# Seven input buffers, squares added to two chunks, and products of ones on PE in the first phase

**Profiler page.** How to read it: one execution, slowest core, us unless ns; L and a number is a source line. 1 busy time by engine, 2 the same in 40 slices (tenths; PEclk the granted TensorE clock), 3 DMA queues, 4 the chain that set the end, 5 groups by cost and what they waited for, 6 DMA issues and landing times.

```text
span 2775.8 us, 39413 instructions; the slowest of 8 cores (2756.2 to 2775.8 us)
## 1 busy us (share of the span) xinstructions
PE 2702.1 (97%) x15848; PEld 1389.4 (50%) x15848; DVE 1609.4 (58%) x2767; ACT 1054.6 (38%) x1739; POOL 383.3 (14%) x479
## 2 busy tenths in 40 slices
PE   5989999999999999999999999999998999999998
PEld 3445545445445555444445555555543555555444
DVE  4677266566676667576367325655666666664334
ACT  5333253434554444233223114343454544432112
POOL 1111102121111111021111110112111111010110
PEclk8999999999999999999999999999999999999999
DMA  7385638696657446455645743668766655345663
GB/s 178 55 99 68 82 40 103 107 139 101 119 99 94 63 63 91 62 76 72 81 61 69 96 62 46 86 120 125 104 109 115 84 65 63 48 61 117 78 87 84
DMA packets 408594, 241.00 MB, mean 87 GB/s; under 512 B 44958, under 2 KB 398654, under 8 KB 408380
## 3 DMA queue, kind: packets, MB, share of 16 engines
q0 software_dynamic: 365936, 181.70, 52.7%
q1 hardware_dynamic: 42044, 56.50, 6.4%
q10 hardware_dynamic: 432, 0.29, 0.1%
HBM read 392.20 MB, written 28.83 MB: 152 GB/s over the span
## 4 chain that ended last, share of the span: by engine, by line
PE 91%; DMA 4%; DVE 3%; ACT 1%; issue 0%; SPq 0%; DVEq 0%; POOL 0%; POOLq 0%; ACTq 0%
PE ps L570 90%; DMA ngs<-arena 2%; PE ps L575 1%; DVE hT L607 1%; DMA arena<-xin 1%; DMA fslot<-ffn_w 1%; DMA arena<-sg_in 0%; DVE xT L607 0%; ACT hT L590 0%; ACT arena L590 0%; DVE gb L597 0%; DMA cst<-consts 0%; DVE arena L607 0%; DVE arena L612 0%; DVE fth L607 0%
## 5 line engine op out<-in xcount | busy, mean ns | idle before, releaser
L570 PE MATMUL ps<-hT,fslot 128*128 128x512 bf16 (+1 forms) x7040 | 1355.4, 350 | 28.1 <-DVE hT L607 16.4
L570 PEld LDWEIGHTS ps<-hT,fslot 128*128 128x128 bf16 x7040 | 631.5, 99 | 697.0 <-DVE hT L607 36.4
L570 PE MATMUL ps<-gb,fslot 128*128 128x512 bf16 (+1 forms) x3376 | 645.3, 349 | 7.8 <-DVE gb L597 5.2
L590 ACT ACTIVATE fth<-ps 128x512 f32<-128x512 f32 (+1 forms) x440 | 231.9, 531 | 845.0 <-PE ps L570 808.9
L597 DVE TENSOR_TENSOR gb<-fth,ps 128x512 bf16<-128x512 f32 (+1 forms) x440 | 266.4, 606 | 469.2 <-PE ps L570 429.9
L627 POOL DMA_DIRECT2D fslot<-ffn_w x270 | 234.8, 871 | 1770.5 <-PE ps L570 1719.4
L570 PEld LDWEIGHTS ps<-gb,fslot 128*128 128x128 bf16 x3376 | 302.0, 98 | 322.0 <-DVE gb L597 6.7
L597 DVE TENSOR_TENSOR xT<-ps,xT 128x512 f32<-128x512 f32 (+1 forms) x576 | 325.3, 605 | 117.3 <-PE ps L570 116.5
L590 ACT ACTIVATE arena<-arena 128x256 bf16<-128x256 f32 (+4 forms) x445 | 213.4, 513 | 369.0 <-DVE arena L607 128.5
L590 ACT ACTIVATE arena<-ps 128x512 f32<-128x512 f32 (+7 forms) x383 | 193.2, 529 | 258.9 <-PE ps L570 216.3
L570 PE MATMUL ps<-hT,gslot 128*128 128x512 bf16 (+1 forms) x1440 | 286.0, 348 | 0.2 <-DVE xT L607 0.2
(11 more groups left out here) (62 smaller groups left out, 1214.5 us busy)
## 6 DMA issues: line engine op xcount, KB each, us to landing
fslot<-ffn_w POOLq DMA_DIRECT2D x234, 512.0 KB, 7.4
gslot<-gla_w_in POOLq DMA_DIRECT2D x32, 512.0 KB, 7.7
arena<-sg_in SPq DMA_DIRECT2D x64, 256.0 KB
ngs<-arena SPq DMA_DIRECT2D x64, 256.0 KB
fslot<-ffn_w POOLq DMA_DIRECT2D x36, 384.0 KB, 6.5
arena<-xin SPq DMA_DIRECT2D x17, 512.0 KB
y<-arena SPq DMA_DIRECT2D x17, 512.0 KB
gslot<-gla_w_in POOLq DMA_DIRECT2D x32, 256.0 KB, 6.9
```

Source lines behind the costliest of these rows:

```text
L570: return P.add("pe", lambda e: e.matmul(out, lhsT, rhs, start=start, stop=stop), reads=[lhsT, rhs], writes=[out], took=max(k, 128) / 2400. ...
L590: return P.add("act", lambda e: e.activation(out, in_, func, bias=bias, scale=scale), reads=reads, writes=[out], took=took)
```

**Timings so far.**

- time, median of 3 runs (range): 2776.28 us (2775.35 to 2779.18)
- profiled execution: time / span of the slowest core: 2777.36 us / 2775.8 us
- PE busy: 2702.1 us (97%), 15848 instructions
- DVE busy: 1609.4 us (58%)
- ACT busy: 1054.6 us (38%)
- DMA, mean over the span: 87 GB/s

**Computes.**

```python
def rmsnorm(x, g):
    xf = x.astype(jnp.float32)
    y = xf * lax.rsqrt(jnp.mean(xf * xf, axis=-1, keepdims=True) + EPS)
    return y.astype(x.dtype) * g

def swiglu(h, w1, w3, w2):
    return (jax.nn.silu(h @ w1) * (h @ w3)) @ w2

for i in range(DEPTH):                      # DEPTH 4, d = 1024, FFN width 2816
    h = rmsnorm(x, norm_mix[i])
    y = pool_mixer(h, ...) if i % 2 == 0 else gla_mixer(h, ...)
    x = x + y
    x = x + swiglu(rmsnorm(x, norm_ffn[i]), ffn_w1[i], ffn_w3[i], ffn_w2[i])
return rmsnorm(x, norm_final), ...          # and the new states
```

**Modification.** Input has seven buffers: the old three, and four in the part of `hT` that belongs to token tiles 2 and 3, which is not yet in use. All loads are asked for in order, seven ahead of the transposes. A paired norm now adds its squares twice on VectorE, eight chunks to four to two, so PE multiplies two chunks by ones, not four. `merge` gets `fill`: where, by its model, a step's first product would wait over 0.8 us for an operand, and the model's PE time is under 230 us, it issues products of ones with ones (128 columns) into a free bank, whose result nobody reads, for the wait less 0.4 us. The model's price of a bf16 addition on VectorE is halved, and the first constants move from ScalarE's DMA queue to SyncE's.

```diff
@@ -398,8 +398,9 @@
         return self.n - 1
 
 HOLD = 0.3
-
-def merge(P, banks, rings, counts, main, groups, slack, behind):
+EARLY = 230.0
+
+def merge(P, banks, rings, counts, main, groups, slack, behind, fill):
     qm = collections.deque(main)
     groups = collections.deque(groups)
     lanes = {}
@@ -413,6 +414,7 @@
         P.trial = P.work = P.stall = 0.0
         P.seen = (set(), set()) if cells else None
         step.fn()
+        P.trial_end = P.trial
         t, seen = max(P.trial, P.at["pe"] + (P.stall if P.stall > HOLD else 0.0)), P.seen
         P.trial = P.seen = None
         banks.back(m)
@@ -476,6 +478,11 @@
             pick = qm.popleft()
         else:
             lanes[pick.lane].popleft()
+        if fill is not None:
+            dry(pick, False)
+            wait = P.trial_end - P.at["pe"] - max(0.0, P.work - 0.3)
+            if P.work > 0.0 and wait > 0.8 and P.at["pe"] < EARLY:
+                fill(int((wait - 0.4) / 0.0563))
         pick.fn()
         have.update(pick.give)
 
@@ -594,8 +601,9 @@
             return 0.16 + n / 960.0
 
         def tt(eng, out, in0, in1, op):
+            fast = not any(P._is_psum(a) or a.dtype != BF16 for a in (out, in0, in1))
             return P.add(eng, lambda e: e.tensor_tensor(out, in0, in1, op), reads=[in0, in1], writes=[out],
-                         took=dve_us(many(out)))
+                         took=dve_us(many(out) * (0.5 if fast else 1.0)))
 
         def ts1(eng, out, in0, s1, op0):
             reads = [in0] + ([] if isinstance(s1, (int, float)) else [s1])
@@ -630,7 +638,7 @@
         def vcol(base, idx):
             return vecs[:, base + idx: base + idx + 1]
 
-        dma("act", cst[:, 0:128], consts_d[:, 0:128])
+        dma("sp", cst[:, 0:128], consts_d[:, 0:128])
         dma("act", vecs[:, :], vecs_d)
         dma("act", cst[:, 128:NCONST], consts_d[:, 128:NCONST])
         dma("pool", smk[:, :], scanm_d)
@@ -731,12 +739,14 @@
             def ones(cs):
                 for c in cs:
                     mm(got["b"][:, 0:n], onesb[:, :], hT[:, c, t0:t0 + n], start=(c == 0),
-                       stop=(c == (3 if pair else NCH - 1)))
+                       stop=(c == (1 if pair else NCH - 1)))
 
             def s2():
                 if pair:
                     lo, hi = hT[:, 0:4, t0:t0 + n], hT[:, 4:8, t0:t0 + n]
                     tt("dve", lo, lo, hi, ALU.add)
+                    lo, hi = hT[:, 0:2, t0:t0 + n], hT[:, 2:4, t0:t0 + n]
+                    tt("dve", lo, lo, hi, ALU.add)
                     return
                 got["b"] = banks.get()
                 ones(range(0, 4))
@@ -744,7 +754,7 @@
             def s3():
                 if pair:
                     got["b"] = banks.get()
-                ones(range(0, 4) if pair else range(4, 8))
+                ones(range(0, 2) if pair else range(4, 8))
                 rs = rstd[rsn.next() % 2 if lane == 0 else lane % 2]
                 act(rs[:, 0:n], got["b"][:, 0:n], AF.Ln, bias=EPS)
                 act(rs[:, 0:n], rs[:, 0:n], AF.Exp, scale=-0.5)
@@ -886,35 +896,33 @@
         USc = PA.f(128)
 
         IF = Area(PA.at)
-        iobuf = STG + [IF.f(1024)]
-
-        def input_steps(si):
-            t0, n = STS[si]
-            steps = []
-
-            def one(t):
-                io = iobuf[t % 3]
-
-                def load():
-                    dma("sp", io, xin[t * 128:(t + 1) * 128, :])
-
-                def turn():
+        hT_f = hT.bitcast(F32)
+        assert hT_f.name == hT.name
+        iobuf = ([a.rearrange("p (h n) -> p h n", h=2) for a in STG + [IF.f(1024)]]
+                 + [hT_f[:, 2 * i:2 * i + 2, 512:1024] for i in range(4)])
+
+        def input_steps():
+            order = list(range(NT // 128))
+
+            def load(k):
+                t = order[k]
+                return Step(lambda: dma("sp", iobuf[k % 7], xin[t * 128:(t + 1) * 128, :].rearrange("p (h n) -> p h n", h=2)),
+                            urgent=True)
+
+            def turn(k):
+                t, io = order[k], iobuf[k % 7]
+
+                def s():
                     for half in range(2):
                         pb = banks.get()
                         for cc in range(4):
-                            c = half * 4 + cc
-                            turn32(pb[:, cc * 128:(cc + 1) * 128], io[:, c * 128:(c + 1) * 128])
+                            turn32(pb[:, cc * 128:(cc + 1) * 128], io[:, half, cc * 128:(cc + 1) * 128])
                         cp("act", xT[:, half * 4:half * 4 + 4, t * 128:(t + 1) * 128],
                            pb[:, :].rearrange("p (c n) -> p c n", c=4))
                         banks.put(pb)
-                return Step(load, urgent=True), Step(turn)
-            pairs = [one(t) for t in range(t0 // 128, (t0 + n) // 128)]
-            steps += [p[0] for p in pairs[:2]]
-            for i, (_, turn) in enumerate(pairs):
-                if i + 2 < len(pairs):
-                    steps.append(pairs[i + 2][0])
-                steps.append(turn)
-            return steps
+                return Step(s)
+            first = [load(k) for k in range(7)]
+            return first, [[turn(k)] + ([load(k + 7)] if k + 7 < len(order) else []) for k in range(len(order))]
 
         def pool_mm_steps(j, t):
             t0, n = STS[t]
@@ -1514,20 +1522,27 @@
                 each = 6 + NCH + 4 + 8
                 p0, p1, p2 = ps[1:each + 1], ps[each + 1:2 * each + 1], ps[2 * each + 1:]
                 side[p].append(ps[0])
-                side[p] += input_steps(0) + p0[:6] + input_steps(1) + p1[:6]
-                more = [s for si in (2, 3) for s in input_steps(si)]
-                per = (len(more) + 7) // 8
+                loads, turns = input_steps()
+                a0, a1 = [[s for k in r for s in turns[k]] for r in (range(0, 4), range(4, 8))]
+                side[p] += loads + a0 + p0[:6] + a1 + p1[:6]
                 for c in range(NCH):
-                    side[p] += p0[6 + c:7 + c] + more[c * per:(c + 1) * per]
-                side[p] += [Step(pump_all, urgent=True)] + p0[14:] + p1[6:]
-                side[p] += input_steps(SAMPLE) + p2[:1] + p2[1:]
+                    side[p] += p0[6 + c:7 + c] + turns[8 + c]
+                side[p] += [Step(pump_all, urgent=True)] + p0[14:] + turns[16] + p1[6:] + p2
                 continue
             side[p] += pool_steps(l, half) if l % 2 == 0 else gla_steps(p, l, half)
         side[8] = final_steps(0)
         side[9] = final_steps(1)
         flat = [x for m in main for x in m]
         groups = [side[0] + side[1], side[2] + side[3], side[4] + side[5], side[6] + side[7], side[8] + side[9]]
-        merge(P, banks, [fring, gring], counts, flat, groups, 0.15, BEHIND)
+        def keep(k):
+            b = banks.free[0]
+            cell = P.cells.get((b.name, 0))
+            if k < 1 or (cell is not None and cell[0] is not None and cell[0].end > P.at["pe"] + 0.1):
+                return
+            for _ in range(min(k, 200)):
+                mm(b[:, 0:128], onesb[:, :], onesb[:, :])
+
+        merge(P, banks, [fring, gring], counts, flat, groups, 0.15, BEHIND, keep)
 
         P.finalize(nc, stack)
         with nc.Block() as block:
```

**Predicted.** PE, busy 97% of the span, was taken as the bound outside the start, and arriving input at the start. Start 20, clock 4 and squares 12 sum to 36 us less: 2740 us, range 2724 to 2762.

**Effect.** The kernel now needs 0.8% less time.

The changed kernel takes 2756.57 us (median) where the kernel before, measured beside it, takes 2776.48 us: 0.992 of it, with a 95% interval of 0.9899 to 0.9941. That is 20 us less; 36 us less had been forecast. Executions in which the cores of one die show a lower granted clock and a longer span than those of the other are left out of every median and ratio here.

What follows compares the result with a forecast made beforehand.

Steps and rivals of the forecast that it cites:

- the start: Up to 53.5 us: PE idles waiting for input loads; seven buffers bring input sooner, about 20 us kept as gain.
- the squares: In 34 of 40 norms PE loses two products of ones each: 12.1 us plus 0.7, less 1 us for VectorE.
- The step that failed: At the kernel's start: input by about 28 us instead of 53.5, so pool chunks and first FFN start some 25 us earlier.
- the forecast's 28 us: At the start: the first eight input tiles, 4 MB at 202 GB/s, with the constants, should be there by about 28 us.
- the 53.5 us: Time up to which the chain of waits ran through input loads before, taken as the arrival of the first eight tiles.
- 4 us by the clock: Products of ones before expected waits keep the higher clock; perhaps 10 us of useful products ran at half speed.
- 0.44 us for the lower level: Time of a 512-column product near 22.9 us, 3.54/8, read as the lower clock level, against 0.22 us later.
- The strongest rival of the forecast: Operands come sooner than modelled, PE waits for weights and VectorE's sum, start's gain lost: near 2785 us; chance of slower 0.04.
- VectorE's extra sum: 34 added sums of some 0.7 us, mostly beside PE work, 1 us subtracted; in the rival, PE waits for them.

**Why the direction and range held, and why the start gave less than half.**

**The main cause.** 2756.6 us lies inside the forecast range of 2724 to 2762 us, 17 us above the likeliest 2740. Most of the gain comes from the squares. With the second addition alone the kernel took 2763.1 us where the kernel before took 2777.3 (ratio 0.995, interval 0.993 to 0.9969), 14 us less; the whole change is faster by 20 us. PE is the bound over most of the span (97% busy before), and 68 products with the matrix of ones leave it, all along the kernel: with the squares alone the lead over the kernel before was 4.4 us at the 41st FFN product that VectorE writes out and 13.4 us at the last. The range held although its largest term, 20 us for the start, was more than twice too large: it allowed 22 us to be lost, and the squares came in whole. That is the width of the range, not a mechanism that was understood.

**The squares were sized rightly.** The forecast took 56 products of 512 columns at 0.216 us and 12 of 128 off PE, 12.8 us, less 1 us for VectorE: 12 us. Measured alone: 14 us, with an interval of about 9 to 19 us, in which a few steps that moved in the order are included. VectorE's 28 additions of 0.69 us show no cost at the end.

**The start was mis-sized: 20 us had been forecast for it.** The step that failed was that the first eight input tiles arrive only by 53.5 us and that the pool chunks and the FFN would therefore start some 25 us earlier. The load that ends at 53.5 us on the chain of waits was for one of the last prompt tiles, and the first pool chunk (VectorE's pooling of the first of the eight feature chunks) did not depend on it: in the kernel before the eighth tile was turned at 30.4 us and the first chunk had begun at 26.9 us (medians of eight cores). With seven buffers and no products of ones ahead of the tiles the eighth is turned at 28.2 us; so the forecast's 28 us was about right, and the 53.5 us that it set against them was not.

The chunk needs four tiles, their copies and squares. In the kernel before and in four kernels with seven buffers and no products of ones ahead of the tiles these waited for the loads: the fourth tile was turned at 19.2 us before and at 17.4 to 19.2 us in the four; in the change, behind the products of ones, at 22.0 us. With the buffers alone the first chunk starts at 26.8 us against 26.9. From there VectorE works 21 us on eight chunks, in both kernels. What the buffers can win is the 7.7 us for which VectorE then idled, because the pool products stood on PE behind transposes of late tiles. They did win that: 6.7 us at the first pool addition (54.4 to 47.7), 12 us at the 41st FFN product. With the squares in, the buffers took the kernel from 2763.1 to 2754.1 us, 9 us. Without the squares the kernel ended only 5 us earlier (2772.2 against 2777.3). There the list of steps came out in another order: 1225 of 2733 instructions of VectorE moved, where the buffers beside the squares moved 34. The lead over the kernel before fell from 11.4 us at the 111th FFN product to 2.5 at the 131st, and from 8.9 at the 331st to 1.2 behind at the 351st. So the 5 us price the new order too; which wait in it costs the time was not traced.

**The products of ones were to return 4 us by the clock; as built they returned nothing.** They did keep the clock up: it was granted at 1.00 from 0 to 60 us, where without them it was 0.83 and 0.81 from 20 to 60 us. Where products of 512 columns stand back to back in the kernel before, they start 426 to 427 ns apart at the lower level (71.2 to 73.8 us) and 215 to 216 ns apart at the higher (from 74.2 us on). The Trainium skill, "TensorE: Matmul & The Clock Gate", section "Wait — 56ns, not 53.3ns?", gives 426.7 and 215.7 ns from start to start; the trace agrees at both levels. The forecast had read 0.44 us for the lower level from eight products at 22.9 us (3.54 us). These came in pairs behind ScalarE's squares, which start 0.95 us apart, so that row does not price the clock, and its nearness to 0.427 us is luck.

But without any product of ones the kernel took 2754.1 us, 0.9921 of the time before, and with them 0.992 and, measured again, 0.9934. The order of the steps is the same in both. What the later ones may bring, the early ones cost. PE works in order: 192 products ran from 3.9 to 17.5 us, while the first tile, where nothing stands ahead of it, is turned at 6.9 to 8.4 us, and more ran between later transposes. That sets the first chunk back (28.9 us against 26.4) and holds the input buffers, so the pooling state was asked for at 48.1 us instead of 41.9, next to the first FFN weights, which were themselves asked for at 50.2 us instead of 47.0; the second of them then landed at 67.9 us instead of 61.1. With the products only behind all the transposes the kernel took 2751.7 us beside 2760.4 for the change on the same chip, and no two runs overlapped: the early products cost about 8 us. With the 229 products ahead of the fourth tile alone left out, the last FFN product came 5.8 us earlier than in the change (2721.9 against 2727.7 us), although the second weight still landed at 65.7 us; so most of the cost hangs on those first products, and the late weights are not all of it.

The strongest rival of the forecast was that products of ones, issued by modelled arrivals, would lose the gain of the start, with a time near 2785 us that no sum led to. In part it happened: the products stood in front of tiles that had landed. VectorE's extra sum, its other half, cost nothing that shows, and the price was below the gain of the squares.

**The sum.** Squares 14 us, buffers 9 beside them (5 without them, in another order), the later products of ones 3 (2722.5 to 2719.5 us at the last FFN product, one execution each on two chips, so no more than a hint), the early ones minus 8: 18 us by these terms (14 with the 5), against 20 and 14 us measured for the change on two occasions. The forecast had 12, 20 and 4.

**What to carry to other kernels.**

Before a wait on the chain is counted as gain, look at when the next engine's first instruction of that stage starts: the chain shows the last wait, not when the stage began, and a stage that ran beside the wait cannot be moved by it. Filling products on an in-order engine are free only where nothing ready can stand behind them; here they did no harm behind the last transpose that frees a buffer, and cost about 8 us in front of tiles whose arrival was only modelled. Where one engine is 97% busy, work taken off it all through the kernel was worth its own sum here, where the stall at the start was worth less than half of what the chain promised. And a part that is put in alone can change the order that a scheduling model lays out: compare the orders before its time is called its price.

**What the runs showed of the hardware that was not expected.**

Four input tiles (2 MB) were turned hardly sooner with seven loads asked for at once than with three: 18.2 us against 19.2 us, at 0.93 and 0.85 of DMA's time in the first 20 us. Why was not traced. And some 30 us at the lower clock level at the start (24 to 34 us on the eight cores without products of ones, 0 to 7 us with them, of the first 200 us) cost little. Products that would take about 12 us at the higher level were started in it (an estimate from their counts and columns; median of eight cores). Had all of them been on the path, their half speed would have cost another 12 us. The late products, which left 3 to 14 us of the lower level (a median of 7), brought the 41st FFN product forward by only 3.5 us (229.0 to 225.5). That PE waited for VectorE and ScalarE there anyway is likely, as these waits come to 19 us of the first 260 on the slowest core without products of ones, but it is not shown. These counts leave out the first 18 to 28 us of the kernels without early products, for which the traces hold no record of the clock.
